# The last feed-forward of a two-block network, with 20 of its 22 gate and up tile pairs by seven block products in place of eight

### What does this kernel compute?

```python
def swiglu(h, w_gate, w_up, w_down):
    return (jax.nn.silu(h @ w_gate) * (h @ w_up)) @ w_down

def second_block(...):
    ...
    x = x + ga2[:, None, :] * rms_norm_2(mixed, g_post_mix[l])

    h = modulate(rms_norm_2(x, g_pre_ff2[l]), sh3, sc3)
    f = swiglu(h, w2_gate[l], w2_up[l], w2_down[l])      # 1024 -> 2816 -> 1024
    x = x + 0.5 * ga3[:, None, :] * rms_norm_2(f, g_post_ff2[l])
    return x
```

### What does the change do?

The first two tile pairs stay as they are. The other 20 tiles are taken two by two, first gate, then up (a step `m` is one such pair of tiles for one of the two matrices). A step is a product of a 2 x 2 block matrix of weights (two output tiles by two halves of the 1024 inputs) and a 2 x 2 block matrix of inputs (the two halves of the inputs by two spans of 256 tokens), computed by Strassen's scheme in Winograd's form: seven products of 4 tiles by 256 tokens, in place of two jobs of 8 tiles by 512 tokens. GpSimd makes the four sums of weight blocks for each step and, once, two of the four sums of input blocks; VectorE makes the other two. Products p1 and then p6 and p7 and p4 are added up in one PSUM bank, p5 and p3 in another; ScalarE copies what stands in a bank out between them, and VectorE adds the copies. The hidden tiles are used in three parts (6, 8 and 8 tiles), each followed by 8 down jobs. Weight loads go through five places of 1024 elements in place of the ring of four, and the high parts of weights through three.

```diff
+DOWN_PARTS = [(0, 6), (6, 14), (14, FT)]
+HT = 256
+NRAW, NSIDE = 5, 3
+PRODUCTS = ["p1", "p5", "p6", "p2", "p7", "p3", "p4"]
+MADE = {name: i + 1 for i, name in enumerate(PRODUCTS)}
...
+            def unit(src, kts):
+                u = Load(len(units), src, kts, P)
+                u.slot = u.n % NRAW
+                u.turn = u.n // NRAW + (sum(ld.slot == u.slot for ld in loads) if u.slot < NS else len(b2["first"]))
+                u.home, u.at = raw_homes[u.slot], side_homes[u.n % NSIDE][:, 0:kts * P]
+                u.after = None if u.n < NRAW else units[u.n - NRAW]
+                units.append(u)
+                return u
+            def part(u, summed=None):
+                u.s = len(splits)
+                clear = [units[u.n - NSIDE]] if u.n >= NSIDE else [first[-1].loads[0]]
+                if u.n < 2:
+                    clear = []
+                splits.append(Part(u.s, slot(u), low(u), high(u), summed or (w_ready[u.slot], 16 * (u.turn + 1)), clear, summed))
+                return splits[-1]
+            def pair_step(m):
+                q, c = m // 2, m % 2
+                at = lambda name: (S["st_made"], 7 * m + MADE[name])
+                u1, u2 = (unit(ins["w2_pair"][2 * q + 2 + i, c], KT) for i in range(2))
+                u1.done, u2.done = at("p2"), at("p4")
+                summed = (S["sum_made"], 4 * m + 4)
+                upper = part(u1)
+                upper.summed = summed
+                twelve = lambda t: t.rearrange("p (k c) -> p k c", k=12)
+                raw, low_sums = (twelve(t) for t in sum_homes[m % 2])
+                sums_of = Part(len(splits), raw, low_sums, twelve(sum_sides[m % 2]), summed,
+                               [sums[m - 2]] if m >= 2 else
+                               [first[-1].loads[0]] if m else [], summed)
+                splits.append(sums_of)
+                sums.append(sums_of)
+                sums_of.done = at("p3")
+                lower = part(u2, summed)
+                b = first[0].buf
+                a_bank, b_bank, d_bank = (2 * ((b + 2) % NB) + 1, 2 * b, 2 * b + 1) if c else (6, 7, 2 * ((b + 1) % NB) + 1)
+                return dict(m=m, q=q, c=c, units=(u1, u2), parts=[upper, sums_of, lower], banks=(a_bank, b_bank, d_bank), raw=raw,
+                            free=None, tiles=(2 * q + 2, 2 * q + 3), of=dict(
+                                p1=(a_bank, upper, 0, B1[0:4]), p5=(b_bank, sums_of, 0, made_of(T1H, T1L)),
+                                p6=(a_bank, sums_of, 4, made_of(T2H, T2L)), p2=(d_bank, upper, 4, B1[4:8]),
+                                p7=(a_bank, lower, 0, made_of(T3H, T3L)), p3=(b_bank, sums_of, 8, B2[4:8]),
+                                p4=(a_bank, lower, 4, made_of(T4H, T4L))))
+            made_at = [first[1].freed, first[3].freed] + [(S["hidden_ready"], hidden0 + t - 1) for t in range(2, FT)]
+            m = 0
+            for n, (a, z) in enumerate(DOWN_PARTS):
+                while m < z - 2:
+                    steps.append(pair_step(m))
+                    m += 1
+                lds = [unit(ins[f"w2_down{n}"][i], z - a) for i in range(KT)]
+                if n == len(DOWN_PARTS) - 1:
+                    lds[KT - 1].at = sum_sides[0][:, 0:(z - a) * P]
+                own = [part(u) for u in lds]
+                if n == len(DOWN_PARTS) - 1:
+                    own[KT - 1].clear = []
+                    edge = halved(lds, lambda u, span: split_job(u, range(8), 0, HID2, span), tile=U, own=own)
+                    break
+                for i, u in enumerate(lds):
+                    j = split_job(u, range(z - a), 0, HID2[0:z - a], TOKENS)
+                    j.freed = mark("f_done")
+                    j.bank = int(i == 0 and j.buf == first[0].buf)
+                    steps.append(dict(m=None, job=j, parts=[own[i]], tiles=made_at[a:z] if i == 0 else (), k=i, n=n,
+                                      left=3 * m - 2 if i == 0 else 0))
+                for s in steps[::-1]:
+                    if s["m"] is None and s["job"].buf == first[0].buf:
+                        after_down = s["job"].freed
+                        break
+                freed_after[m + 1 - m % 2 if m % 2 == 0 else m] = after_down
+            for s in steps:
...
+            def weight_sums(st):
+                m, (u1, u2) = st["m"], st["units"]
+                for u in (u1, u2):
+                    pool.wait_ge(w_ready[u.slot], 16 * (u.turn + 1))
+                if m >= 2:
+                    pool.wait_ge(S["st_made"], 7 * (m - 2) + MADE["p3"])
+                add = lambda out, x, y: nc.gpsimd.tensor_tensor(out, x, y, ALU.add).then_inc(S["sum_made"], 1)
+                upper, lower, raw = slot(u1), slot(u2), st["raw"]
+                add(raw[:, 0:4, :], lower[:, 0:4, :], lower[:, 4:8, :])
+                pool.wait_ge(S["sum_made"], 4 * m + 1)
+                add(raw[:, 4:8, :], raw[:, 0:4, :], upper[:, 0:4, :])
+                add(lower[:, 0:4, :], lower[:, 0:4, :], upper[:, 0:4, :])
+                pool.wait_ge(S["sum_made"], 4 * m + 2)
+                add(raw[:, 8:12, :], raw[:, 4:8, :], upper[:, 4:8, :])
+            def last_block():
+                sts = [st for st in b2["steps"] if st["m"] is not None]
+                weight_sums(sts[0])
+                for n in b2["mix"]["pre"]:
+                    wait(pool, n["done"][KT - 1])
+                h0, h1 = (U[:, :, a:z] for a, z in SPANS)
+                nc.gpsimd.tensor_tensor(T1, h0[:, 0:4, :], h1[:, 0:4, :], ALU.subtract).then_inc(S["t_apart"], 1)
+                nc.gpsimd.tensor_tensor(T3, h1[:, 4:8, :], h1[:, 0:4, :], ALU.subtract).then_inc(S["t_apart"], 1)
+                for st in sts[1:]:
+                    weight_sums(st)
...
+            def seven_products():
+                for st in b2["steps"]:
+                    m = st["m"]
+                    if m is None:
+                        if st["left"]:
+                            pe.wait_ge(S["st_value"], st["left"])
+                        split_lin(st["job"], st["tiles"])
+                        continue
+                    if m >= 2:
+                        pe.wait_ge(S["st_value"], 3 * m - 3)
+                        if st["c"]:
+                            pe.wait_ge(S["hidden_ready"], hidden0 + 2 * st["q"])
+                        else:
+                            pe.wait_ge(S["act_ready"], silu0 + 3 * st["q"])
+                    elif m == 1:
+                        for j in (b2["first_jobs"][0], b2["first_jobs"][3]):
+                            wait(pe, j.freed)
+                    if st["free"] is not None:
+                        wait(pe, st["free"])
+                    for i, name in enumerate(PRODUCTS):
+                        bank, part, at, xs = st["of"][name]
+                        pe.wait_ge(S["w_low"], part.s + 1)
+                        if m == 0 and name in ("p5", "p6", "p7", "p4"):
+                            wait(pe, b2["t_low"][{"p5": 0, "p6": 4, "p7": 8, "p4": 9}[name]])
+                        if name in ("p6", "p7", "p4", "p3"):
+                            pe.wait_ge(S["st_copied"], 4 * m + {"p6": 1, "p3": 2, "p7": 3, "p4": 4}[name])
+                        begins = name in ("p1", "p5", "p2")
+                        out = PS[:, bank, 0:HT]
+                        for k, (xh, xl) in enumerate(xs):
+                            wh, wl = part.high[:, at + k, :], part.low[:, at + k, :]
+                            mm(out, wh, xh, start=begins and k == 0, stop=False, skip_group_check=True)
+                            mm(out, wh, xl, start=False, stop=False, skip_group_check=True)
+                            last = mm(out, wl, xh, start=False, stop=k == 3, skip_group_check=True)
+                        last.then_inc(S["st_made"], 1)
...
+            def high_part(p):
+                wait(act, p.ready)
+                for user in p.clear:
+                    done(act, user)
+                A(p.high, p.raw, ACT.Copy).then_inc(S["w_high"], 1)
+            def high_sum(x, dst, bias=None):
+                if bias is None:
+                    A(dst, x, ACT.Copy).then_inc(S["x_high"], 1)
+                    return
+                for k in range(4):
+                    A(dst[:, k, :], x[:, k, :], ACT.Identity, bias=bias[:, k:k + 1]).then_inc(S["x_high"], 1)
+            def seven_products():
+                copy = lambda dst, bank: A(dst, PS[:, bank, 0:HT], ACT.Copy).then_inc(S["st_copied"], 1)
+                steps = b2["steps"]
+                for n, st in enumerate(steps):
+                    ahead = steps[n + 1]["parts"] if n + 1 < len(steps) else b2["last"]["own"][0:2]
+                    if st["m"] is None:
+                        for p in ahead:
+                            high_part(p)
+                        continue
+                    m, q, c, (a_bank, b_bank, _) = (st[x] for x in ("m", "q", "c", "banks"))
+                    at = lambda name: act.wait_ge(S["st_made"], 7 * m + MADE[name])
```

(187 more changed lines are left out.)

92 lines of the change are left out of this document (60 added, 32 removed).

### What did one profiled run look like?

One profiled execution on the slowest core, in us unless ns is written; L12 is line 12 of the kernel. 1 busy time (PEld: TensorE's weight loads), 2 busy tenths in 40 slices (PEclk: granted clock), 3 DMA queues, 4 the chain that ended last, 5 costly groups with the idle time before them and its releaser, 6 DMA issues.

```text
span 3022.1 us, 52922 instructions
## 1 busy us (share of the span) xinstructions
PE 2967.1 (98%) x22196; PEld 2594.6 (86%) x22196; DVE 1748.0 (58%) x3408; ACT 1008.4 (33%) x1772; POOL 228.7 (8%) x450
## 2 busy tenths in 40 slices
PE   9999999999999999999999999999999999999998
PEld 8777999999999997789998788877888875788887
DVE  5564677457656347557755764647546555743334
ACT  4655322332212246543333221223222324532222
POOL 0131212000000010222210000000000000000000
PEclk9999999999999999999999999999999999999999
DMA  6201111245534331111224453422334331223232
GB/s 204 92 29 36 62 62 63 76 141 169 168 112 127 110 124 43 41 45 63 70 71 147 157 186 113 164 95 84 115 102 142 124 108 39 84 63 102 87 106 76
DMA packets 75588, 302.54 MB, mean 100 GB/s; under 512 B 10793, under 2 KB 13225, under 8 KB 70361
## 3 DMA queue, kind: packets, MB, share of 16 engines
q1 hardware_dynamic: 58968, 230.04, 23.6%
q0 software_dynamic: 16384, 69.13, 6.4%
HBM read 288.51 MB, written 14.63 MB: 100 GB/s over the span
## 4 chain that ended last, share of the span: by engine, by line
PE 92%; DVE 3%; ACT 3%; issue 1%; POOL 0%; DMA 0%; DVEq 0%; ACTq 0%; POOLq 0%
PE acc L1149 18%; PE acc L1150 18%; PE acc L1151 18%; PE acc L1600 5%; PE acc L1601 5%; PE acc L1602 5%; ACT temps L2095 2%; PE acc L1475 2%; PE acc L1416 1%; PE acc L1184 1%; PE acc L1838 1%; PE acc L1666 1%; PE acc L1645 1%; PE acc L1449 1%; PE acc L1322 1%
## 5 line engine op out<-in xcount | busy, mean ns | idle before, releaser
L1150 PE MATMUL acc<-normed_r,toep_r 128*128 128x512 f32 (+2 forms) x1792 | 620.6, 346 | 0.0
L1962 ACT ACTIVATE toep_r<-ring 128x1024 fp32r<-128x1024 f32 (+2 forms) x332 | 384.3, 1158 | 618.7 <-PE acc L1151 618.7
L2519 DVE TENSOR_TENSOR ring_r<-ring,toep_r 128x1024 fp32r<-128x1024 f32 (+2 forms) x328 | 442.1, 1349 | 242.7 <-ACT toep_r L1962 242.2
L1150 PEld LDWEIGHTS acc<-normed_r,toep_r 128*128 128x128 f32 x1792 | 336.7, 188 | 42.9 <-issue 0.2
L1149 PE MATMUL acc<-work_r,toep_r 128*128 128x512 f32 (+2 forms) x1076 | 357.4, 332 | 0.1
L1151 PE MATMUL acc<-work_r,ring_r 128*128 128x512 f32 (+2 forms) x1076 | 355.6, 331 | 0.0
L1149 PE MATMUL acc<-mixed_r,toep_r 128*128 128x264 f32 (+1 forms) x1056 | 342.7, 325 | 0.1
L1151 PE MATMUL acc<-mixed_r,ring_r 128*128 128x264 f32 (+1 forms) x1056 | 338.8, 321 | 0.0
L1150 PE MATMUL acc<-work_r,toep_r 128*128 128x512 f32 (+2 forms) x968 | 322.2, 333 | 0.0
L1600 PE MATMUL acc<-residual_r,toep_r 128*128 128x264 f32 (+1 forms) x1024 | 300.4, 293 | 1.6 <-DVE mixed L2771 1.6
L1601 PE MATMUL acc<-normed_r,toep_r 128*128 128x264 f32 (+1 forms) x1024 | 291.6, 285 | 0.0
(11 more groups left out here) (457 smaller groups left out, 5420.7 us busy)
## 6 DMA issues: line engine op xcount, KB each, us to landing
ring<-in_w_pair SPq DMA_DIRECT2D x172, 512.0 KB, 3.5
ring<-in_w_down SPq DMA_DIRECT2D x64, 704.0 KB, 4.1
ring<-in_w_gb SPq DMA_DIRECT2D x64, 640.0 KB, 3.9
extra<-in_w_ada POOLq DMA_DIRECT2D x18, 1024.0 KB, 5.8
toep<-in_w_ada POOLq DMA_DIRECT2D x18, 1024.0 KB, 5.4
ring<-in_w_tm SPq DMA_DIRECT2D x24, 512.0 KB, 4.2
ring<-in_w_out SPq DMA_DIRECT2D x24, 512.0 KB, 3.6
ring<-in_w_fm SPq DMA_DIRECT2D x20, 512.0 KB, 4.0
```

Of the source, the lines that this page charges most:

```text
L1150: mm(out, wh, xl[:, a:z], start=False, stop=False)
L1962: A(high(ld), slot(ld), ACT.Copy).then_inc(S["w_high"], 1)
L2519: V.tensor_tensor(low(ld), slot(ld), high(ld), ALU.subtract).then_inc(S["w_low"], 1)
```

### How fast was the old version?

| | before |
|---|---|
| time, median of 3 runs | 3024.45 us (3023.45 to 3024.64) |
| span of the profiled execution | 3022.1 us |
| mean granted TensorE clock | 0.993 |
| TensorE matmul busy | 2967.1 us (98%) |
| TensorE weight load busy | 2594.6 us (86%) |
| VectorE busy | 1748.0 us (58%) |
| ScalarE busy | 1008.4 us (33%) |
| GpSimd busy | 228.7 us (8%) |
| chain of waits: share of TensorE | 92% |
| matmuls | 22196 |

### What was predicted before the run?

The prediction took the kernel to be bound, where the change acts, by TensorE issuing matmuls. It summed 3024 - 33 + 32 + 5 + 10 = 3038 us and predicted 3037 us, range 3014 to 3068.

### What happened to the run time?

The edit cost 1.7% of the run time.

The changed kernel takes 3075.7 us (median of 4 runs, 3074.2 to 3076.8) against 3024.1 us (median of 4 runs of the kernel before): a ratio of 1.0171, 95% interval 1.0159 to 1.0184. It is 51.6 us slower, in the forecast direction and beyond the forecast range.

A forecast was written before the change was run, and what follows sets the result against it.

The forecast's parts named there:

- the gain of the cheaper products: Block products: a step over two tiles goes from 10.9 to 9.3 us; twenty steps give back 33 us.
- the cost of the gaps between down jobs: Down projection: VectorE drains, then makes the next low part; TensorE stands 1.8 to 2.1 us behind 16 jobs, about 32 us.
- the first step: Input sums, low parts and first hidden tiles pass VectorE in a row before the fourth to seventh product: some 5 us.
- the waits in the other steps: Sums on GpSimd, then ScalarE's work before the seventh product, miss 8 us by half a microsecond: 10 us over the kernel.
- The path that the prediction described: GpSimd's four sums, nearly 5 us, then ScalarE's rounding, about 2.6 us, then the copy that the seventh product waits for.
- this row of operations: On VectorE before the first step's fourth to seventh product: input sums, their high and low parts, first hidden tiles; some 5 us.
- The way to a faster kernel that it named: GpSimd and ScalarE keep ahead, start covered, gaps of 1.4 us: 3013 us; chance of over 0.2% faster 0.14.

### Why was the prediction right in its direction and short by 39 us?

The prediction said 3037 us (3014 to 3068); the kernel takes 3075.7 us against 3024.1 us. The mechanism that it named for the loss is the one that the runs show. What failed are the sizes of four terms of its sum, all to the same side: the gain of the cheaper products (33 us, measured 22.9), the cost of the gaps between down jobs (32 us, measured 42.6, since the clock that falls in them was left out), the first step (5 us, measured 10.8) and the waits in the other steps (10 us, measured 19.1).

**Main cause.** Between two down jobs VectorE first waits for the job to end, drains it, and only then makes the low part of the next job's weights. TensorE stands for 1.9 or 2.2 us behind 12 of the 16 jobs and for 2.4 to 2.9 us behind the other four. With the low part made ahead of the drain, and nothing else moved, the kernel took 3031.8 us: 43.9 us of the loss of 51.6 us. The prediction named this mechanism and its size of 32 us: in the trace the 16 distances between jobs hold 34.8 us of waiting. This step was right.

**The clock, left out.** The down jobs were 42.6 us over their undisturbed time, 7.8 us more than the waits. In and around five gaps the granted clock falls to half (1.2 in place of 2.4 GHz) for 3.4 us each; neighbouring matmuls of 512 columns are then 0.43 us apart in place of 0.23. Four of the five stretches lie in down jobs and lengthen these by 6.4 us; the fifth lies in the block-product step behind them and lengthens it by 1.6 us. Of what is left of the 7.8 us, 0.7 are there without any gap too. With spare matmuls in the gaps the five stretches went: the down jobs took 113.9 us in place of 119.7, the waits between them stayed, and the kernel took 3071.0 us, 4.7 us less. The prediction priced a gap at its own length.

**The gain, mis-sized.** The prediction put a block-product step at 84 x 111 ns = 9.3 us against 10.9 us, 33 us for 20 steps (by these two figures 32). An undisturbed step takes 9.87 us, 117.5 ns a matmul, against 24 x 2 x 229.5 ns = 11.0 us: the gain was 22.9 us at best. The 111 ns came from dividing 5 us by the 45 matmuls that a row names. A matmul is recorded for 0.28 us, so some that began earlier, or end later, are counted in such a short stretch (43 of the 45 began in it). Over 78 us the same reading gives 666 matmuls, 117 ns each (from:to, length, then busy time and count of matmuls, weight loads, VectorE, ScalarE and GpSimd, then the granted clock, the DMA share and GB/s):

```profile
2868.00:2946.00 78.00, 78.00 (x666) 78.00 (x665) 51.82 (x70) 44.12 (x68) 11.37 (x24) 1.00 0.38 109
```

That line is from the kernel in which the low part came first and GpSimd made no weight sums.

**The other steps, 19 us over in place of 10.** The 19 steps behind the first take 206.6 us, where 19 x 9.87 = 187.5 us would do; 1.6 us of that is the half clock named above. With the low part first and the sums kept they took 205.3 us, and with the weight sums left out as well 187.6 us, and the kernel 3007.2 us. The prediction took GpSimd for nearly 5 us a step. An addition of 512 elements takes 1.3 to 1.4 us alone and up to 2.9 us beside VectorE, and the four begin only when a load has landed. This is GpSimd, then ScalarE, in one even step, for the gate matrix, of the changed kernel (timeline: start, length, engine, line, operation, and in brackets the idle time before it and what ended it):

```profile
2815.82 1.44 POOL L1243 TENSOR_TENSOR toep<-ring 128x512 f32<-128x512 f32 x1 [5.16 <-DMA ring<-in_w_pair]
2817.34 1.35 POOL L1243 TENSOR_TENSOR toep<-toep,ring 128x512 f32<-128x512 f32 x1
2818.65 1.74 POOL L1243 TENSOR_TENSOR ring<-ring 128x512 f32<-128x512 f32 x1
2820.35 2.27 POOL L1243 TENSOR_TENSOR toep<-toep,ring 128x512 f32<-128x512 f32 x1
...
2822.65 1.50 ACT L2165 ACTIVATE work_r<-toep 128x1536 fp32r<-128x1536 f32 x1 [1.74 <-POOL toep L1243]
2824.05 1.04 ACT L2165 ACTIVATE toep_r<-ring 128x1024 fp32r<-128x1024 f32 x1
2824.99 0.37 ACT L2177 ACTIVATE work<-acc 128x256 f32<-128x256 f32 x1
```

The load lands at 2815.8 us, the sums end at 2822.6 us, ScalarE rounds them and the next block, and copies the bank out at 2825.0 us; TensorE starts the seventh product behind that copy, 0.9 us late. The path that the prediction described is the right one for the even steps, and the time in it was short by the load and by GpSimd's slower additions. The load itself is issued only at 2812.1 us, when the fourth product of the step before has freed one of the five places; from there to the copy it is 12.9 us. More places weren't tried.

In odd steps, for the up matrix, the wait comes by another way, and the prediction had no term for it: the third product starts 1.6 us late. Its bank must be copied out by ScalarE, whose program first has a silu that waits for a value of VectorE's; VectorE, busy without a break, comes to that value late, and five of its operations ahead of it and the value itself are slowed beside GpSimd. Two of these, then ScalarE (the silu, and the copy):

```profile
2803.31 2.51 DVE L2797 TENSOR_TENSOR toep_r<-toep,work_r 128x1536 fp32r<-128x1536 f32 x1
2805.75 1.51 DVE L2842 TENSOR_TENSOR work<-work 128x256 f32<-128x256 f32 x1
...
2807.35 0.42 ACT L2209 ACTIVATE work<-work 128x256 f32<-128x256 f32 x1 [4.48 <-DVE work L2842]
2808.46 0.37 ACT L2177 ACTIVATE lb<-acc 128x256 f32<-128x256 f32 x1
```

Without the sums the same two shapes take 1.76 and 0.42 us.

Is it lateness or is it VectorE, which slows down beside GpSimd? With the sums replaced by quick fills and as many idle operations of GpSimd behind the signal, VectorE's low part took 1.44 us in the mean in place of 1.22, and the 19 steps took 189.6 us. So a VectorE slowed by operations that nobody waits for makes 2 of the 18 us; the other 16 need the sums. In the even steps the trace shows that they are late. In the odd steps it stays open how much is lateness and how much a VectorE that the sums slow just at these moments, as the idle operations began some 2 us later behind the landing of a load.

**The first step, 11 us over in place of 5.** It takes 20.7 us. VectorE builds two of the input sums and all low parts in a row, and beside GpSimd's additions each operation of 1024 elements takes 2.3 us, the first of them 3.4 (VectorE, timeline of the changed kernel):

```profile
2663.03 3.44 DVE L2797 TENSOR_TENSOR ring_r<-ring,toep_r 128x1024 fp32r<-128x1024 f32 x1
2666.39 2.31 DVE L2866 SCALAR_TENSOR_TENSOR con<-con,normed 128x1024 f32<-128x1024 f32 x1
2668.62 2.29 DVE L2803 TENSOR_TENSOR con_r<-con,con_r 128x1024 fp32r<-128x1024 f32 x1
2670.84 2.29 DVE L2870 SCALAR_TENSOR_TENSOR toep<-con,normed 128x1024 f32<-128x1024 f32 x1
2673.16 2.56 DVE L2807 SCALAR_TENSOR_TENSOR con_r<-con,small,con_r 128x256 fp32r<-128x256 f32 x4
2675.64 1.75 DVE L2797 TENSOR_TENSOR ring_r<-ring,toep_r 128x1536 fp32r<-128x1536 f32 x1
```

The second product waits 8.7 us for the last of these, and in that wait the clock falls to half for 10.2 us. The prediction had this row of operations, but expected the wait at the fourth to seventh product. Without the weight sums the three operations in the middle take 1.2 to 1.3 us and the wait at the second product is 4.6 us; but the step takes 19.4 us, only 1.0 us less than with the sums and the low part first, since the third product then waits too and more of the half clock, which lasts as long, falls on matmuls. So the prediction missed the clock here as well. A shorter program for the first step wasn't tried.

The terms together, for the profiled executions: 3022.1 - 22.9 (gain) + 42.6 (down jobs) + 10.8 (first step over 9.87 us) + 19.1 (other steps) + 1.3 (ahead of the products and behind them) = 3073.0 us. The prediction had -33, +32, +5 and +10. The 1.3 us hide a fifth cost that it put at nothing: GpSimd's sums for the first step slow VectorE's residual sum and norm ahead of the first product (operations on 256 elements take 1.40 and 1.48 us in place of 0.43 and 0.48), and from one and the same matmul 40 us earlier to that product it takes 2.8 us more than before (42.7 against 39.8 us, and 38.2 us with the sums left out); the profiled execution had been 2.0 us ahead of the other up to there, by the scatter between executions.

The way to a faster kernel that it named, 3013 us with quiet steps, a covered start and gaps of 1.4 us, rested on the gain of 33 us. With the 22.9 us of undisturbed steps, 16 gaps of 1.4 us (22 us) alone take the gain, an estimate from these figures that comes out near the time before. With no gaps and no weight sums at all the kernel takes 3007.2 us, 17 us less than before. With the sums kept and only the gaps gone it takes 3031.8 us, since what is left of the steps (225.7 us with the first) is over the 220.3 us of the eight products.

### What carries over to other kernels?

When a step is put behind a wait in an in-order engine's program, ask what the next job needs from that engine: work for the next job goes ahead of the drain of this one. A cheaper product must be priced at its undisturbed rate, from a stretch long enough that the edges don't count, and then with all that feeds it; here 11.0 us of matmuls a step became 9.9, and the engine that feeds them ate 17.7 of the 22.9 us so gained, by coming late and by slowing another. Gaps of 2 us in a busy TensorE can cost more than their length, through the clock.

### What did the runs show of the hardware?

- Five times, in 16 gaps, a regular pattern of gaps of mostly 1.9 or 2.2 us between bursts of 4 to 5.5 us of matmuls brought the granted clock to half for 3.4 us, though no single gap was longer than 2.9 us; the same pattern with the gaps filled stayed at full clock.
- VectorE's operations with two SBUF inputs and GpSimd's additions hold each other up: 1024 elements take 1.22 us alone, up to 2.3 us beside additions of 512 elements and 3.4 us beside one of 1024; GpSimd's 512 elements take 1.3 us alone and up to 2.9. VectorE's cast of 512 elements, with one SBUF input, was held up too (0.43 us, and 1.4 us beside GpSimd). Its additions with one operand in PSUM (256 elements) stayed at 0.41 to 0.42 us throughout. With GpSimd mostly filling memory (60 fills and 20 additions of 32 elements in the kernel without sums) the low part was back at 1.22 us. The Trainium skill, "SBUF — State Buffer", section "Who interferes with whom", says that a VectorE instruction with two SBUF inputs contends with a GpSimd instruction that reads SBUF and not with one that only writes it; the traces agree, with 2.3 us beside additions and 1.22 us beside fills.
- In the undisturbed stretches of the kernel before, fp32r matmuls of 512 columns are 229.5 ns apart and those of 256 columns 117.5 ns: two of half the size cost 2.4% more than one.
